# Encoder block on eight cores: a packed triangular inverse with two fills for one, and its side work moved between engines

## The chip, the cores and the metric

One Trainium2 chip, all eight of its cores, each with its own share of the work and no traffic between them. The metric is device microseconds of the slowest core for one launch. TensorE's clock is granted by the chip at one of two levels, 2.4 GHz (1.0 in the profile) or 1.2 GHz (0.5).

## The reference

A hybrid encoder block on a sequence of 512 tokens of width 1024, one layer, in float32.

```python
n = rms_norm(h, g_mix)
b_a, c_a, x_a, qkv, z, beta_f, beta_b, alpha_f, alpha_b, gate_a, gate_dn = split(n @ w_in)
y_a = c_a * dwconv_centred(b_a * x_a, conv_a)
q, k, v = split(silu(dwconv_centred(qkv, conv_qkv)))          # 4 heads of 128
o = gated_delta_rule(q, k, v, g_f, bt_f) + flip(gated_delta_rule(flip(q), ...))
y_dn = rms_norm(o, g_dn_norm) * silu(z)
h = h + (sigmoid(gate_a) * (y_a @ w_a_out) + sigmoid(gate_dn) * (y_dn @ w_dn_out)) @ w_o
h = h + square(relu(rms_norm(h, g_ffn) @ w_ff1)) @ w_ff2
h = h + sigmoid(rms_norm(h, g_ple) @ w_ple_gate) * (p @ w_ple_proj)
return rms_norm(h, g_final)
```

The delta rule works in chunks of 64 tokens. For each chunk and head it needs the inverse of a unit triangular 64x64 matrix, I + A, where A comes from the products of the keys, a decay between each two positions and a factor beta for each row.

## The kernel before

Each core makes the output of its own 64 tokens, but the scans need keys and values of all 512, so every core computes these for the whole sequence. Positions lie in eight chunks, two to a block of 128 partitions (NB = 4 blocks), in an order of the core's own: the chunks that come before it in the forward scan, its own chunk, and those that come before it in the backward scan. The own chunk takes part in both directions.

**Start.** The input is split in a high and a low part (n_hi, n_lo). The key and value weights come in eight tiles of 128 columns (kv tiles 0 to 7: four heads of keys, four of values); ScalarE makes the high part of a tile (kv_hi, L1095), VectorE or GpSimd the low part (kv_lo, L522), and TensorE adds three products per tile, input slice and half (L708 to L710): a kv unit is 6 matmuls, a tile 8 units. Each tile is normed (L1335), convolved on ScalarE and VectorE (L1101, L1338, L1339) and put through SiLU (L1103). The tuple VECTOR_SPLITS says which tiles' low parts are VectorE's; GpSimd has tiles 2 to 5.

**The matrix A.** The decays between positions are a product on TensorE (`decay`, L762) and an exponential on ScalarE. `factors` and `coefficients` multiply in beta by masks, the first group on VectorE, the second on GpSimd. `kk` makes the keys' products (L777) in pieces of 32x32 blocks, with the own half of columns first, and VectorE multiplies (L1449). `key_factors` and `make_k` multiply by minus one over the squared key length (L1454).

**The inverse.** It is kept packed: 32x32 blocks, 20 sets (four blocks of four heads, and the own chunk's backward direction as four more), in two groups of ten. `seed` makes the first level, and GpSimd makes all other levels by masks (`level_masked`, L568 and L570, into z_wide and a_wide). Then for levels 0 to 4: `grow` multiplies by the level and adds the identity on VectorE (L1466), `join` makes two products that ScalarE evacuates (L1145, L1147); `cross` and `cross2` join the two halves. Each of these products is `blocks`, 40 matmuls of 32x32 by 32 (L785). The profile counts a float32 matmul as two records, so such a product has 80; kv matmuls count once. A product needs the evacuation of the one before it in its group, so other work is put between.

**Around it.** `key_lengths` and `scan_columns` are chains of tiny VectorE operations for what follows. `decayed_keys` scales the keys for the maps, four operations of 128x512 on GpSimd (L1736).

**Maps and scan.** `maps` (L854) and `links` turn the inverses into one map per chunk, VectorE finishes these (L1509), and the scan applies them in turn: `base` (L887), `step` (L897), and at the end `own_out`, whose products with the kept states go through the helper `four` (L827).

**Dense work.** All other weights come as a stream of 63 slabs of 1 MB each, after four slabs of kv weights. The stream's order is the order of use. A slab lands in one of 14 slots: five of ring_a, which first hold the kv weights, six of ring_b, free only when all kv tiles are done (they lie over the input's parts), two of ring_c, free after the links, and a_wide, free late in the scan. SyncE issues the loads in order, each after the wait for its slot. A unit of a job is two matmuls of 64x512 (L996, four records), one for each of two panels; a job of one panel has one. Jobs 1 and 3 are halo rows (L1012). After a job come ScalarE's evacuation (`evac`), transposes (`turn`, L1036) and `finish`.

**The order.** `make_schedule` writes one list of steps, and each engine runs its own parts of the steps in that order. Kv units of tiles 4 to 7 and then dense steps stand in the list `dense`; `fill(n)` takes n units from it, `upto(step)` all up to a step. START_FILL, INVERSE_FILL, MAPS_FILL and SCAN_FILL are the numbers of units at the inverse's start, behind each of its products, behind each step of the maps, and behind each step of the scan.

```python
    upto(("tokens", KV_TILES - 1))
    upto(("finish", job_at("q") + 1))
```

These two lines stand between the inverse and the maps. In the order of before, the inverse's fills are all kv units, so the two lines bring in the first unit jobs, some 20 units, turns and all. Its loads are planned from the same list (LOADS, SLOT, FREED_BY).

Of the kernel before, what the change touches and what calls it, by code (L numbers as in the profile page):

```python
# [52 lines left out]
VECTOR_SPLITS = (0, 1, *range(H + 2, KV_TILES))  # L53
# [120 lines left out]
START_FILL, INVERSE_FILL, MAPS_FILL, SCAN_FILL = 3, 1, 1, 3  # L174
# [4 lines left out]
def make_schedule():  # L179
# [6 lines left out]
              4: {1: [("decay", 0), ("decay", 1), ("coefficients", 0), ("coefficients", 1)]}}  # L186
# [117 lines left out]
def encoder_block(nc, x_in, x_own, p_own, stream, cols_in, masks_in, out):  # L304
    with ExitStack() as ctx:
# [27 lines left out]
        k_cols = sb("k_cols", [P, 6, NB * H])  # L333
# [72 lines left out]
        off_c = c_lin[:, A_N:A_N + GROW * Q].rearrange("p (l n) -> p l n", l=GROW)  # L406
        n_c = [by_set(lin[:, i * X_N:(i + 1) * X_N]) for lin in (z_lin, a_lin) for i in range(LEVELS // 2)]
# [154 lines left out]

        def level_masked(eng, l):
# [6 lines left out]
            return eng.tensor_tensor(n_c[l][:, NB * H:], a_all[:, 0, :, half],  # L570
# [39 lines left out]

        def factors(eng, g, link):

            b_of, f_of = (beta[:, g * GB:(g + 1) * GB, d * H:(d + 1) * H] for d in (1, 0))
            eng.tensor_tensor(y[:, g], over(f_of, C), spread_over(inc_c[0]), ALU.mult)
            link(eng.tensor_tensor(ax[:, g], over(b_of, C), spread_over(inc_c[1]), ALU.mult))
            return eng.tensor_tensor(y[:, g], y[:, g], ax[:, g], ALU.add)
# [55 lines left out]
        def _(pe):  # L672
# [78 lines left out]
            def decay(g):  # L751
# [6 lines left out]
                for d in range(DIRS):  # L758
                    gates = flat(gate_x[d][:, g])
                    for x in range(2):  # L760
                        for t in range(4):
                            last = mm(bank(g, GH)[quarter(t), :, quarter(x)], strict[d][:, quarter(t)],  # L762
                                      gates[:, :, quarter(x ^ t % 2)], start=d + x == 0, stop=d + x == 2)
                last.then_inc(dsum_s, 1)

            def kk(g):
# [3 lines left out]
                def keys(i, t):  # L770
                    at = (g * GB + i // H) * P + t * Q
                    return k_t[:, i % H, at:at + Q]
# [292 lines left out]
        def _(act):  # L1065
# [89 lines left out]

            def maps(b):
# [115 lines left out]
            def final():  # L1272
# [6 lines left out]
                     "maps": maps, "base": base, "step": state_made, "o_norm": o_norm, "evac": evac, "row_norm": row_norm, "finish": finish, "final": final}  # L1279
# [6 lines left out]
        def _(dve):  # L1286
# [101 lines left out]
            def key_factors():  # L1388

                dve.wait_ge(ksq_s, NB * H)  # L1390
                sq, inv_sq, minus = k_cols[:, 0, :], k_cols[:, 4, :], k_cols[:, 5, :]
# [3 lines left out]
                link(V.tensor_scalar(minus, inv_sq, -1.0, None, ALU.mult))  # L1395
                for d in range(DIRS):
                    V.tensor_tensor(c1[:, :, d, :], beta[:, :, d * H:(d + 1) * H],
                                    inv_sq.rearrange("p (c h) -> p c h", c=NB), ALU.mult)
# [37 lines left out]
            def coefficients(g):  # L1436

                if g == 0:
                    dve.wait_ge(beta_s, 1)
                    dve.wait_ge(dsum_s, g + 1)  # L1440
                    factors(V, g, link).then_inc(coef_s[g], 1)
                dve.wait_ge(coef_s[g], 1)
                dve.wait_ge(dexp_s, g + 1)
                V.tensor_tensor(a_t[:, g], a_t[:, g], y[:, g], ALU.mult).then_inc(kdec_s[g], 1)

            def kk(g):
                dve.wait_ge(kk_s[g], 1)
                dve.wait_ge(kdec_s[g], 1)
                link(V.tensor_tensor(flat(a_t[:, g]), bank(g, GH), flat(a_t[:, g]), ALU.mult))  # L1449

            def make_k(g):

                minus = k_cols[:, 5, :].rearrange("p (b h) -> p b h", b=NB)[:, g * GB:(g + 1) * GB]
                link(V.tensor_tensor(a_t[:, g], a_t[:, g], over(minus, C), ALU.mult))  # L1454

            def seed():
# [4 lines left out]
                V.tensor_tensor(xt_c, n_c[0], ident32[:].unsqueeze(1).broadcast_to([P, SH, Q]), ALU.add).then_inc(seed_s, 1)  # L1461

# [203 lines left out]
            def final():  # L1666
# [5 lines left out]
                for i in range(2):  # L1672
# [6 lines left out]
                     "coefficients": coefficients, "kk": kk, "make_k": make_k,  # L1679
                     "seed": seed, "grow": grow, "cross": cross, "cross2": cross2, "maps": maps,  # L1680
# [8 lines left out]
        def _(pool):  # L1689
# [222 lines left out]
```

## Time and profile before

| what | value |
|---|---|
| runs shown | 385.82, 389.61, 390.23 us; median 389.61 |
| profiled execution | 383.68 us |
| its span, slowest core (3) | 381.9 us (all cores 371.5 to 381.9) |
| TensorE busy | 301.3 us, 79% of the span |
| VectorE, ScalarE, GpSimd busy | 116.1, 99.3, 49.0 us |
| mean granted clock, core 3 | 0.907 |
| DMA | 74.93 MB, mean 196 GB/s |

The rows below are of core 3 in that execution. Times are microseconds from the first instruction. A row of the timeline has the start, the duration, the engine, the line, what is written and read, the count, and in brackets the idle time before it and what ended it. Bracketed "issue" means that nothing which the profile shows was waited for.

### The profile page before, as it was taken

To read this page: it belongs to the slowest core of one execution; us is meant where nothing else is said; L and a number is where in the kernel's file an instruction comes from. 1 tells how busy PE (TensorE), PEld (TensorE's weight loads), DVE (VectorE), ACT (ScalarE), POOL (GpSimd) and SP (SyncE) were. 2 spreads that over 40 slices of the span, in tenths; PEclk is the share of its full clock that TensorE was granted. 3 is DMA by queue.
4 is the path that set the end of the run, shared out by engine and by line. 5 is a ranking of instruction groups with operands and counts; after the bars stand their busy time and mean duration, and the time that the engine had idled before them with its cause. 6 is when DMAs were issued, how large, how long until landed. Compare 5 with 4: busy or idle time off the path is not lost.

```text
span 381.9 us, 9618 instructions; the slowest of 8 cores (371.5 to 381.9 us)
## 1 busy us (share of the span) xinstructions
PE 301.3 (79%) x4398; PEld 191.6 (50%) x4398; DVE 116.1 (30%) x243; ACT 99.3 (26%) x206; POOL 49.0 (13%) x49
## 2 busy tenths in 40 slices
PE   0779989771858758777999899998889999575863
PEld 0769887660747647642546475553334333121233
DVE  1843576667222121132332721221111000000114
ACT  4722587243041020200232111152121120000132
POOL 0750242637300000010000040000000000000000
PEclk9976996986796898868999999999999999999985
DMA  7996130120003000049975395999999999999800
GB/s 198 314 328 149 71 113 0 25 92 0 6 3 113 5 3 5 3 152 320 347 308 199 148 358 172 320 319 333 326 354 343 343 348 348 348 319 335 352 2 27
DMA packets 15577, 74.93 MB, mean 196 GB/s; under 512 B 3632, under 2 KB 6320, under 8 KB 7088
## 3 DMA queue, kind: packets, MB, share of 16 engines
q1 hardware_dynamic: 15536, 74.31, 57.4%
q8 instruction: 35, 0.57, 0.6%
q14 instruction: 6, 0.05, 0.0%
HBM read 74.04 MB, written 0.26 MB: 195 GB/s over the span
## 4 chain that ended last, share of the span: by engine, by line
PE 63%; DVE 12%; DMA 11%; issue 8%; ACT 4%; SPq 1%; DVEq 0%; ACTq 0%
PE dense L996 24%; DMA ring_b<-stream 9%; PE extra L785 8%; PE dense L708 5%; PE dense L709 3%; PE dense L710 3%; DMA xn<-x_in 2%; PE dense L1036 2%; DVE n_lo L1307 2%; PE extra L887 2%; PE extra L854 2%; PE extra L897 2%; PE extra L827 1%; PE extra L762 1%; PE extra L721 1%
## 5 line engine op out<-in xcount | busy, mean ns | idle before, releaser
L708 PE MATMUL dense<-n_hi,kv_hi 128*128 128x264 f32 x128 | 45.9, 359 | 15.9 <-DVE kv_lo L522 12.9
L709 PE MATMUL dense<-n_lo,kv_hi 128*128 128x264 f32 x128 | 41.4, 323 | 0.1
L710 PE MATMUL dense<-n_hi,kv_lo 128*128 128x264 f32 x128 | 41.1, 321 | 0.0
L708 PEld LDWEIGHTS dense<-n_hi,kv_hi 128*128 128x128 f32 x128 | 28.7, 224 | 18.2 <-DVE kv_lo L522 13.1
L785 PE MATMUL extra<-ring_c 32*32 32x32 f32 x1440 | 18.7, 207 | 14.4 <-issue 14.4
L996 PE MATMUL dense<-ring_b,k_t 128*64 128x512 f32 x80 | 28.9, 596 | 1.0 <-issue 1.0
L709 PEld LDWEIGHTS dense<-n_lo,kv_hi 128*128 128x128 f32 x128 | 29.1, 227 | 0.5 <-issue 0.4
L710 PEld LDWEIGHTS dense<-n_hi,kv_lo 128*128 128x128 f32 x128 | 29.0, 227 | 0.0
L996 PE MATMUL dense<-ring_a,k_t 128*64 128x512 f32 x72 | 25.0, 595 | 2.0 <-ACT conv_t L1208 1.0
L996 PE MATMUL dense<-ring_b,k_tok 128*64 128x512 f32 x56 | 21.6, 596 | 4.9 <-DMA ring_b<-stream 4.9
L785 PEld LDWEIGHTS extra<-ring_c 32*32 32x32 f32 x1440 | 16.6, 119 | 17.1 <-issue 15.9
L1208 ACT ACTIVATE conv_t<-dense 128x512 f32<-128x512 f32 x12 | 7.2, 599 | 68.1 <-PE dense L996 63.7
L996 PE MATMUL dense<-ring_b,n_own 128*64 128x512 f32 x64 | 22.5, 609 | 0.0
L996 PE MATMUL dense<-ring_a,n_own 128*64 128x512 f32 x72 | 21.9, 675 | 0.0
L996 PE MATMUL dense<-ring_a,k_tok 128*64 128x512 f32 x48 | 19.2, 600 | 2.3 <-DMA ring_a<-stream 2.3
L1641 DVE TENSOR_TENSOR h_t<-h_t,dense 128x256 f32<-128x256 f32 x4 | 1.7, 417 | 48.6 <-PE dense L1036 48.6
L996 PEld LDWEIGHTS dense<-ring_a,k_t 128*64 128x64 f32 x72 | 7.6, 137 | 14.0 <-issue 12.8
L785 PE MATMUL extra<-ring_c,z_wide 32*32 32x32 f32 x320 | 4.7, 213 | 12.2 <-DVE ring_c L1466 8.8
L1036 PEld LDWEIGHTS dense<-masks,conv_t 128*128 128x128 f32 x56 | 6.2, 146 | 15.2 <-issue 6.5
L996 PEld LDWEIGHTS dense<-ring_b,k_tok 128*64 128x64 f32 x56 | 6.3, 137 | 15.0 <-issue 8.3
L1145 ACT ACTIVATE ring_c<-extra 128x320 f32<-128x320 f32 x8 | 3.5, 438 | 39.2 <-PE extra L785 39.2
L1036 PE MATMUL dense<-masks,conv_t 128*128 128x128 f32 x56 | 9.6, 297 | 5.0 <-ACT conv_t L1205 2.9
(309 smaller groups left out, 518.6 us busy)
## 6 DMA issues: line engine op xcount, KB each, us to landing
ring_a<-stream SPq DMA_DIRECT2D x28, 1024.0 KB, 14.1
ring_b<-stream SPq DMA_DIRECT2D x28, 1024.0 KB, 14.3
ring_c<-stream SPq DMA_DIRECT2D x7, 1024.0 KB, 13.2
a_wide<-stream SPq DMA_DIRECT2D x3, 1024.0 KB, 17.1
xn<-x_in SPq DMA_DIRECT2D x4, 528.0 KB, 9.1
ring_a<-stream SPq DMA_DIRECT2D x2, 512.0 KB, 9.3
masks<-masks_in SPq DMA_DIRECT2D x1, 800.0 KB, 12.6
h_t<-x_own SPq DMA_DIRECT2D x1, 256.0 KB, 12.4
```

What stands on the lines that cost most here:

```text
L708: mm(o, kv_hi[:, i % 2, w], n_hi[:, k, t], start=first_k, stop=False)
L709: mm(o, kv_hi[:, i % 2, w], n_lo[:, k, t], start=False, stop=False)
L710: last = mm(o, kv_lo[:, i % 2, w], n_hi[:, k, t], start=False, stop=last_k)
L721: last = mm(extra[half(e), 0, b * 16:(b + 1) * 16], xn[:, k, at:at + C], cols[:, C_W16 + k * 16:C_W16 + (k + 1) * 16], start=k + b == 0, s ...
L785: last = mm(compact_bank(at)[quarter(t ^ out_of), i - g * GS, :], lhs(i, quarter(t)), rhs(i, quarter(t)), start=True, stop=True)
L854: last = mm(at_head(at, half(e))(h), lhs[half(e), b * H + h, :], rhs[half(e), b, h, :], start=True, stop=True)
L887: last = mm(step_bank(n, h), k_tok[half(e), b, h, :], v_tok[half(e), b, h, :], start=h % 2 == 0, stop=n == 0 and h % 2 == 1)
L897: last = mm(step_bank(n, h), step_map[n][:, h, :], states[(n - 1) % 2][:, h, :], start=False, stop=h % 2 == 1)
L996: last = mm(dense[half(e), j % 2, :], x, weights(*at), start=first_k, stop=last_k)
L1036: last = nc.tensor.transpose(turned(j)[:, i * P:(i + 1) * P], src, ident)
L1208: A(tok_sb[:, j % 2, :], dense[:, j % 2, :], ACT.Copy).then_inc(evac_s, 1)
L1307: V.scalar_tensor_tensor(n_lo[:, k, :], xn[:, k, :], gain(k), n_hi[:, k, :].bitcast(F32), ALU.mult, ALU.subtract).then_inc(nlo_s, 1)
```

## The change

VectorE makes the low parts of all kv tiles. Two units of fill stand behind every product of the inverse in place of one, four in place of three at its start, two in place of three behind a scan step. As the inverse has 24 places for fills, it now takes all kv units and most of the first unit jobs in. The other levels are made by VectorE, one at a time, behind each level's `grow`; key lengths and scan columns come behind the first product, and the decayed keys are made by ScalarE after the third level. The factors of beta by masks are gone: one column per position (minus_c1) holds minus beta over the squared length for the direction of its chunk, and the own chunk's other direction is a product of its own (a_own). `kk` and `decay` make both halves in one matmul, by a view with the halves swapped, and `blocks` leaves out the half of the four own sets that nothing reads.

```diff
-VECTOR_SPLITS = (0, 1, *range(H + 2, KV_TILES))
+VECTOR_SPLITS = tuple(range(KV_TILES))
...
-START_FILL, INVERSE_FILL, MAPS_FILL, SCAN_FILL = 3, 1, 1, 3
+START_FILL, INVERSE_FILL, MAPS_FILL, SCAN_FILL = 4, 2, 1, 2
...
-              4: {1: [("decay", 0), ("decay", 1), ("coefficients", 0), ("coefficients", 1)]}}
+              4: {1: [("decay", 0), ("decay", 1)]}}
...
     s += [("key_factors",), ("make_k", 0), ("make_k", 1), ("seed",)]
-    upto(("kv_conv", H))
-    s += [("key_lengths",), ("scan_columns",), ("decayed_keys",)]
     fill(START_FILL)
     for l in range(GROW):
         for what in ("grow", "join") if l else ("grow",):
             for g in range(GROUPS):
                 s.append((what, g, l))
                 fill(INVERSE_FILL)
+                if l == 0 and g == 0:
+                    s += [("key_lengths",), ("scan_columns",)]
+            if what == "grow":
+                s.append(("level", l + 1))
+        if l == 2:
+            s.append(("decayed_keys",))
...
-            return eng.tensor_tensor(n_c[l][:, NB * H:], a_all[:, 0, :, half],
+            return eng.tensor_tensor(n_c[l][:, NB * H:], a_own[:, :, half],
...
             def decay(g):
-                    for x in range(2):
-                        for t in range(4):
-                            last = mm(bank(g, GH)[quarter(t), :, quarter(x)], strict[d][:, quarter(t)],
-                                      gates[:, :, quarter(x ^ t % 2)], start=d + x == 0, stop=d + x == 2)
+                    for t in range(4):
+                        last = mm(bank(g, GH)[quarter(t)].rearrange("p i (x n) -> p i x n", x=2), strict[d][:, quarter(t)],
+                                  own_half_first(gates, t % 2), start=d == 0, stop=d == 1)
...
             def kk(g):
                 for i in range(GH):
-                    for x in range(2):
-                        for t in range(4):
-                            last = mm(bank(g, GH)[quarter(t), i, quarter(x)], keys(i, t), keys(i, t ^ x), start=True,
-                                      stop=True)
+                    for t in range(4):
+                        keys = k_t[:, i % H:i % H + 1, (g * GB + i // H) * P + t // 2 * C:][:, :, 0:C]
+                        last = mm(bank(g, GH)[quarter(t), i:i + 1].rearrange("p i (x n) -> p i x n", x=2),
+                                  keys[:, 0, quarter(t % 2)], own_half_first(keys, t % 2), start=True, stop=True)
...
             def blocks(g, at, lhs, rhs, out_of=0, rhs_of=0):
-                    for t in range(4):
+                    for t in range(4) if i < NB * H else (2, 3):
...
+            def decayed_keys():
+
+                act.wait_ge(scol_s, 1)
+                act.wait_ge(kcopy_s, H)
+                act.wait_ge(dsum_s, GROUPS)
+                for b in range(NB):
+                    for h in range(H):
+                        last = A(k_run[:, b, h, :], k_tok[:, b, h, :], ACT.Copy, scale=run[:, 2, b, h:h + 1])
+                    last.then_inc(krun_s, 1)
...
             def key_factors():
-                link(V.tensor_scalar(minus, inv_sq, -1.0, None, ALU.mult))
...
+                link(last)
+                for d in range(DIRS):
+                    last = V.tensor_tensor(minus_c1[:, d], c1[:, :, d, :], over(small_cols(C_ROW + d * NB, NB), H), ALU.mult)
+                link(last)
+                link(V.scalar_tensor_tensor(minus_c1[:, DIRS], minus_c1[:, 0], -1.0, minus_c1[:, 1], ALU.mult,
+                                            ALU.subtract))
+                link(V.tensor_scalar(minus_c1[:, 0, 0, :], c1[:, 0, 1, :], -1.0, None, ALU.mult))
...
             def make_k(g):
-                minus = k_cols[:, 5, :].rearrange("p (b h) -> p b h", b=NB)[:, g * GB:(g + 1) * GB]
-                link(V.tensor_tensor(a_t[:, g], a_t[:, g], over(minus, C), ALU.mult))
+                if g == 0:
+                    link(V.tensor_tensor(a_own, a_t[:, 0, 0], over(minus_c1[:, 0, 0, :], C), ALU.mult))
+                link(V.tensor_tensor(a_t[:, g], a_t[:, g], over(minus_c1[:, DIRS, g * GB:(g + 1) * GB, :], C), ALU.mult))
...
+            def level(l):
+
+                level_masked(V, l).then_inc(n_s, 1)
...
-            def seed():
-
-                pool.wait_ge(seed_s, 2)
-                pool.wait_ge(maskc_s, 1)
-                for l in range(1, LEVELS):
-                    level_masked(G, l).then_inc(n_s, 1)
-
-            def decayed_keys():
-
-                pool.wait_ge(scol_s, 1)
-                pool.wait_ge(kcopy_s, H)
-                for b in range(NB):
-                    G.tensor_tensor(k_run[:, b], k_tok[:, b], over(run[:, 2, b, :], P), ALU.mult).then_inc(krun_s, 1)
```

By the list that the changed `make_schedule` writes, counted out: the kv tiles end behind grow of level 3 in the first group, the dense work goes on from there in the inverse as far as the first unit of job 4, the maps' fills reach job 6, the scan's end job 7. In the order of before, the inverse ends with the last kv unit, the maps begin within job 2, and the scan's end lies at the first unit of job 7.

## Rows read from the trace of the kernel before

**Rows 1.** The page, part 2: mean DMA share in tenths, 40 slices of 9.55 us.

```profile
DMA  7996130120003000049975395999999999999800
```

**Rows 2.** Table of stretches, core 3: busy time of each engine, granted clock, DMA share.

```profile
82.00:95.00 13.00, 4.87 (x172) 4.31 (x172) 9.61 (x25) 5.09 (x6) 9.97 (x11) 0.65 0.01 1
...
110.00:130.00 20.00, 15.01 (x637) 13.31 (x637) 4.21 (x7) 3.57 (x7) 0.00 (x0) 0.74 0.17 57
...
215.00:254.00 39.00, 37.74 (x219) 22.18 (x220) 10.01 (x24) 7.42 (x16) 4.58 (x6) 1.00 0.84 292
...
316.00:353.00 37.00, 26.53 (x112) 8.22 (x111) 0.69 (x1) 0.60 (x1) 0.00 (x0) 1.00 1.00 337
```

**Rows 3.** The chain of waits from 95 to 170 us: shares by line.

```profile
by line: PE extra L785 38.4%; issue 29.4%; PE dense L708 12.6%; PE dense L709 8.0%; PE dense L710 7.5%; PE extra L739 2.2%; DVE kv_lo L522 1.6%; DVE ring_c L1487 0.9%; DVE z_wide L1479 0.8%; DVE ring_c L1466 0.5%; DVE own_x L1485 0.0%
```

**Rows 4.** Timeline of TensorE, 103 to 108 us, kv matmuls between left out.

```profile
103.06 0.59 PE L785 MATMUL extra<-ring_c 32*32 32x32 f32 x46 [1.12 <-issue]
...
104.51 0.85 PE L785 MATMUL extra<-ring_c 32*32 32x32 f32 x76
...
106.90 0.94 PE L785 MATMUL extra<-ring_c 32*32 32x32 f32 x84 [1.54 <-issue]
```

**Rows 5.** Queue of instructions (packets, MB, share); a small load (count, KB, us).

```profile
q8 instruction: 35, 0.57, 0.6%
...
dirs_c<-masks_in SPq DMA_DIRECT2D x8, 24.0 KB, 10.5
```

**Rows 6.** Timeline around the second level's start, and one convolution tap later.

```profile
84.71 1.71 POOL L568 TENSOR_TENSOR z_wide<-ring_c 128x512 f32<-128x512 f32 x1
...
85.34 1.64 DVE L1339 SCALAR_TENSOR_TENSOR conv_t<-sq_x,cols,conv_t 128x512 f32<-128x512 f32 x1
...
94.08 1.23 DVE L522 TENSOR_TENSOR kv_lo<-ring_a,kv_hi 128x1024 fp32r<-128x1024 f32 x1
...
95.85 1.29 PE L785 MATMUL extra<-ring_c,z_wide 32*32 32x32 f32 x80 [8.81 <-DVE ring_c L1466]
...
109.76 0.75 DVE L1339 SCALAR_TENSOR_TENSOR conv_t<-sq_x,cols,conv_t 128x512 f32<-128x512 f32 x1
```

**Rows 7.** Timeline of the keys' products.

```profile
71.49 2.37 PE L777 MATMUL extra<-k_t 128*32 128x32 f32 x233
...
75.86 0.39 PE L777 MATMUL extra<-k_t 128*32 128x32 f32 x23 [2.00 <-issue]
```

**Rows 8.** The chain of waits in the maps: four ScalarE operations of 128x128.

```profile
192.30 1.15 ACT v_tok L1167 x4
```

**Rows 9.** Timeline of TensorE: kv matmuls, a product of blocks, a halo step, dense units.

```profile
77.04 0.29 PE L708 MATMUL dense<-n_hi,kv_hi 128*128 128x264 f32 x1
...
78.49 0.28 PE L708 MATMUL dense<-n_hi,kv_hi 128*128 128x264 f32 x1
...
143.95 1.29 PE L785 MATMUL extra<-ring_c,a_wide 32*32 32x32 f32 x80
...
178.50 1.06 PE L1012 MATMUL dense<-ring_a,sig_d 128*32 128x512 f32 x8
...
179.50 3.65 PE L996 MATMUL dense<-ring_a,n_own 128*64 128x512 f32 x16
```

**Rows 10.** Chain: inverse's end, maps' start, scan's output; timeline of SyncE: six loads.

```profile
167.73 0.79 PE extra L785 x38
...
187.39 1.89 PE extra L854 x32
...
253.27 1.02 PE extra L827 x8
...
165.14 4.90 SPq L638 DMA_DIRECT2D ring_b<-stream  x6
```

**Rows 11.** The chain of waits in the scan: two steps.

```profile
226.90 1.09 PE extra L897 x8
...
230.94 1.09 PE extra L897 x8
```

More of the change, by code:

```diff
@@ L332, in encoder_block @@
         c1 = sb("c1", [P, NB, DIRS, H])
-        k_cols = sb("k_cols", [P, 6, NB * H])
+        k_cols = sb("k_cols", [P, 5, NB * H])
+        minus_c1 = sb("minus_c1", [P, DIRS + 1, NB, H])
         k_sq = sb("k_sq", [P, NB * H])
@@ L561, in quarter, with own_half_first @@
             return slice(t * Q, (t + 1) * Q)
+        def own_half_first(m, h):
+            halves = m.rearrange("p i (x n) -> p i x n", x=2)
+            return halves[:, :, ::-1] if h else halves
         def level_masked(eng, l):
@@ L609, in tiles @@
             return a[:, i * H:(i + 1) * H, :]
[L611 to L616, printed above, removed]
         block = ctx.enter_context(nc.Block())
@@ L1278, in _ @@
                      "gate_sums": gate_sums, "key_lengths": key_lengths, "decay": decay, "join": join, "cross": cross,
-                     "maps": maps, "base": base, "step": state_made, "o_norm": o_norm, "evac": evac, "row_norm": row_norm, "finish": finish, "final": final}
+                     "decayed_keys": decayed_keys, "maps": maps, "base": base, "step": state_made, "o_norm": o_norm, "evac": evac, "row_norm": row_norm, "finish": finish, "final": final}
             for what, *at in SCHEDULE:
@@ L1394, in key_factors @@
                 link(V.reciprocal(inv_sq, sq))
-                link(V.tensor_scalar(minus, inv_sq, -1.0, None, ALU.mult))
                 for d in range(DIRS):
-                    V.tensor_tensor(c1[:, :, d, :], beta[:, :, d * H:(d + 1) * H],
-                                    inv_sq.rearrange("p (c h) -> p c h", c=NB), ALU.mult)
+                    last = V.tensor_tensor(c1[:, :, d, :], beta[:, :, d * H:(d + 1) * H],
+                                           inv_sq.rearrange("p (c h) -> p c h", c=NB), ALU.mult)
+                link(last)
[5 more added lines that the diff above has]
+                link(V.tensor_scalar(minus_c1[:, 0, 0, :], c1[:, 0, 1, :], -1.0, None, ALU.mult))
             def key_lengths():
@@ L1434, in spread @@
                                 .broadcast_to([P, GB, H, C]), ALU.mult).then_inc(gx_s[g], 1)
[L1436 to L1444, printed above, removed]
             def kk(g):
                 dve.wait_ge(kk_s[g], 1)
-                dve.wait_ge(kdec_s[g], 1)
+                dve.wait_ge(dexp_s, g + 1)
                 link(V.tensor_tensor(flat(a_t[:, g]), bank(g, GH), flat(a_t[:, g]), ALU.mult))
             def make_k(g):
-                minus = k_cols[:, 5, :].rearrange("p (b h) -> p b h", b=NB)[:, g * GB:(g + 1) * GB]
-                link(V.tensor_tensor(a_t[:, g], a_t[:, g], over(minus, C), ALU.mult))
+                if g == 0:
+                    link(V.tensor_tensor(a_own, a_t[:, 0, 0], over(minus_c1[:, 0, 0, :], C), ALU.mult))
+                link(V.tensor_tensor(a_t[:, g], a_t[:, g], over(minus_c1[:, DIRS, g * GB:(g + 1) * GB, :], C), ALU.mult))
             def seed():
@@ L1678, in _ @@
                      "key_factors": key_factors, "key_lengths": key_lengths, "scan_columns": scan_columns, "spread": spread,
-                     "coefficients": coefficients, "kk": kk, "make_k": make_k,
-                     "seed": seed, "grow": grow, "cross": cross, "cross2": cross2, "maps": maps,
+                     "kk": kk, "make_k": make_k,
+                     "seed": seed, "level": level, "grow": grow, "cross": cross, "cross2": cross2, "maps": maps,
                      "links": links, "base": base, "step": state_made, "own_qk": own_qk_, "rows": rows, "own_q": own_q_,
@@ L1743, in spread @@
                                 .broadcast_to([P, GB, H, C]), ALU.mult).then_inc(gx_s[g], 1)
-            def coefficients(g):
-                if g == 1:
-                    pool.wait_ge(beta_s, 1)
-                    pool.wait_ge(dsum_s, g + 1)
-                    factors(G, g, link).then_inc(coef_s[g], 1)
             def finish(t):
@@ L1776, in halo_make @@
                 G.tensor_tensor(halo_sel[:, 2:4], halo_sum[:], halves[1][:, 0:2], ALU.mult).then_inc(halo_s, 1)
-            parts = {"squares": squares, "split": split, "compact_masks": compact_masks, "seed": seed, "decayed_keys": decayed_keys,
-                     "coefficients": coefficients, "spread": spread, "halo_make": halo_make, "finish": finish}
+            parts = {"squares": squares, "split": split, "compact_masks": compact_masks,
+                     "spread": spread, "halo_make": halo_make, "finish": finish}
             for what, *at in SCHEDULE:
```

6 lines of the change are left out of this document (2 added, 4 removed).

## The prediction

> **What bounds the kernel now.** I read the busy shares by slice first, then the table of stretches, then the chain of waits stage by stage, then the timeline at the two places where TensorE stands still. The DMA row shows two regimes [rows 1]: nearly nothing from slice 10 to 17 (86 to 162 us), and a saturated stream from about 239 us to slice 38 (363 us). The weight stream is idle while the packed inverse runs and is the limit at the end. The table says the same [rows 2]: from 82 to 95 us TensorE is busy 4.87 of 13 us at a granted clock of 0.65; from 215 to 254 (the scan) it is busy 37.74 of 39; from 316 to 353 it is busy 26.53 of 37 and the stream runs at 337 GB/s, 3.1 us for a slab of 1 MB.
>
> Inside the inverse the chain names TensorE's small products and "issue", 29.4% of 75 us, which is 22 us in which nothing that the profile shows is waited for [rows 3]. The timeline gives the shape [rows 4]: 46 block matmuls, a kv unit of 6, 76 block matmuls, then 1.54 us of nothing. That is 128 matmuls with 128 weight loads, 256 instructions, from gap to gap, and the resumptions lie 3.84 us apart (103.06 to 106.90). The instruction queue moves 35 packets in the run [rows 5], and 2 times 4398 TensorE instructions over 35 is 251 for a packet. So I read the gaps as code loading: one packet for some 256 instructions, at best every 3.9 us (call this F). From 95.85 to 168.5 us [rows 6, 10] the schedule holds 2240 block matmul records, 20 kv units and two turns, 4736 instructions or 18.5 packets; 18.5 x 3.9 is 72.2, and the stretch is 72.7 us long. What is filled in beside the blocks is therefore nearly free until a packet holds 3.9 us of work.
>
> The Trainium skill ("Runtime: NRT & Kernel Launch", instruction fetch mechanics) has code streamed in blocks of 256 instructions and calls the cost of crossing a block mostly hidden. The block size agrees with the spacing above; "hidden" does not agree with 22 us of gaps. Taken at its word the gaps would have another cause and would stay: the first rival below.
>
> **The change, part by part.**
>
> *Low weight parts on VectorE.* Tiles 2 to 5 move from GpSimd, each 1.23 us on VectorE [rows 6], 4.9 us in all. Those for tiles 2 and 3 come in stretches where VectorE waits for TensorE's kv tiles; the one for tile 4 goes ahead of the gate spreads and the one for tile 5 into the place of the removed coefficient products. I cost them at 0; if the cover were gone, 1.2 us for tile 4.
>
> *Coefficients gone, keys' products in wider pieces.* kk shrinks from 256 records of 32 columns to 128 of 64. It took 2.37 and 0.39 us with a gap of 2.00 between [rows 7]; with one packet's worth of instructions the gap goes and about 2.5 us are left: -2.3. The decay products have half the instructions and the same columns: 0 (between -2.5 and +2.5). The key factors gain about four tiny operations and a 128x256 product, +1.1. The seed is then ready about 1.2 us earlier.
>
> *The first product.* Today the second level waits 8.81 us for a VectorE evacuation [rows 6] that is queued behind the key lengths, the scan columns and the low weights of tile 6. These run beside GpSimd's level masks (84.71, 1.71 us): a convolution tap takes 1.64 us there and 0.75 elsewhere. After the change GpSimd is empty here and the key lengths and scan columns come behind the first evacuation, but still ahead of the second group's. Forward from the seed at 81 us: convolution of tile 4 (pieces of 0.75) and its SiLU to 85.5, ScalarE's high part of tile 6 to 86.6, VectorE's low part to 87.9, first evacuation 88.4, key lengths 89.5, scan columns 91.4, second evacuation 91.9, the level mask that VectorE now makes (0.97) 92.9. The level starts at 93.0 instead of 95.85: **-2.9**, the 1.2 above within it. The later level masks come behind an evacuation and more than 8 us ahead of their use: 0. The decayed keys become 16 ScalarE operations; four like them take 1.15 us [rows 8], so 4.6 us, and the convolution of tile 7 stands behind them; TensorE has 3.6 us of other work before it needs that tile's turn, so 1 to 2 us of waiting, counted below.
>
> *The inverse with two units per product.* Prices [rows 9]: 80 block records 1.29 us with their start-up, 15 ns each in a row; twelve kv records from 77.04 to 78.49, so 0.73 for a unit of six; four dense units of two panels in 3.65, 0.91 to 0.94 each; a halo step 1.0. The second group loses the unused halves of four sets: 64 records for 80. From the second level on 2016 block records are left. By the new order the kv tiles run out at grow of level 3; until there: 944 blocks (14.1), 17 kv units (12.4), two turns of tokens (1.3), 27.8 us of work, 2108 instructions, 8.2 packets, 32.1 us by F. So 32.0. After it: 1072 blocks (16.1), 16 dense units (15.0), one single-panel unit (0.5), 6 halo steps (6.0), two job turns (1.4), two turns of tokens (1.3), 40.3 us of work in 9.4 packets (36.7 by F). Work exceeds F, so the gaps should nearly vanish; with 2 us of waits it is 42.5. Now the weight stream runs beside it: all kv tiles done at 125 us free six slots that are today issued at 165.14 [rows 10]. What F is under a full stream the trace doesn't show. From below it stays 3.9; each instruction packet took 0.6% x 16 x 381.9 / 35 = 1.05 us [rows 5], and from above a 24 KB load behind others took 10.5 us to land [rows 5]. A small transfer on a queue of its own is nearer to the first; I take 4.7 per packet, 44.5 us. Maps then begin at 93 + 32 + 44.5 = 169.5, where today the inverse's last blocks end at 168.5 and the dense units that follow it last until 187.4 [rows 10]. 187.4 - 169.5 is 17.9: the 2.9 above and **-15.0** more.
>
> The Trainium skill ("DMA: Bandwidth & Descriptors", arbitration) says that each DMA engine takes turns between queues a packet at a time, so a fetch would wait behind weight packets. That speaks against the change; it is the second rival. No run here shows it yet.
>
> *Maps and scan.* From maps to the scan's end the new order lacks 6 two-panel units, 4 halo steps and a single-panel unit, and has 5 other units and a turn: -5.8 -4.0 -0.5 +4.7 +0.6 = -5.0; the scan is bound by TensorE (37.74 of 39 us), and steps have followed each other 4.04 us apart with only 1.87 us of fill [rows 11], which is what two fills leave. Some 0.6 us of turns go to shorter waits. **-5.6**. Today the scan's output reaches its products through `four` at 253.3 [rows 10]; then at 253.3 - 2.9 - 15.0 - 5.6 = 229.8.
>
> *The end.* From there to the end it is 128.6 us today. Five units fewer: -4.7. Slabs: 63 dense ones; today the last lands at 363, so 63 - 110/3.1 = 27.5 have landed at 253. In the new order 18 slabs are used up by the scan's end and 14 slots are full: 31 to 32 landed. 31.5 x 3.1 = 98 us of stream, then the 19 us that follow the last landing today: 117. TensorE alone: 128.6 - 4.7 - 10.5 (its idle time from 316 to 353) = 113. With some of both, 118: **-10.6**.
>
> Sum: 2.9 + 15.0 + 5.6 + 10.6 = 34 us. Span 381.9 becomes 348, the profiled execution 383.7 becomes 349.7. That execution lies 5.9 us under the median of 389.6; I carry the difference over: **355.6 us**.
>
> **Rivals.**
> 1. *The gaps stay and the fills cost their full time.* For: nothing in the trace names the gaps' cause. Against: their spacing in instructions. Work 27.8 + 40.3, gaps 22.1 x 2016/2240 = 19.9, sum 88 for 76.5, so 11.5 us more than forecast: 367 us.
> 2. *Code loading collides with the weight stream, and the kernel is slower.* Place: the 9.4 packets from 125 us to maps. For: saturated engines, and 10.5 us for a small load. Against: a 1 us packet on its own queue. At F = 10.5 it adds 9.4 x 5.8 = 54 us: 410. It eats the whole gain from F = 8.3 on. Halfway (F 7.5 to 8.2) it comes out within 2%: 382 to 389.
> 3. *VectorE takes over the inverse.* For: it gets 4.9 us of low weights, 4.9 us of level masks, and stays in order. Were the key lengths and scan columns as slow as beside GpSimd, the second level would start 2 us later, and each of the three convolutions that it takes ahead of a second group's evacuation could cost its four pieces of 0.75: 2 + 9 = 11, 367 us. Against: it is busy 4.21 of 20 us inside the inverse today [rows 2].
> 4. *Better than forecast.* No loading penalty and a fuller clock in the stretch that has 0.65 now: 347.
>
> **How the numbers follow.** Forecast 0.50, rival 1 0.22, rival 3 0.12, better 0.05, rival 2 slower 0.06, its halfway case 0.05. The range runs from 342 (rival 4's 347 less 2.5 for the decay products, and less 2.5 if the packets of the inverse's first part have little gap left) to 375 (rival 1's 367 with 0.8 us more for each of the 9.4 packets), which leaves out rival 2. Faster by over 2% 0.89, within 2%, about what a measurement here can tell from no change, 0.05, slower 0.06.
>
> **What would show it.** Right: the wait of 8.81 us at the second level shrinks to about 6; issue in the inverse falls from 22 us to under 10; maps begin near 170; the six loads issue near 125; the stream is full at the scan's end. Wrong: issue gaps of 1.5 us still at every 128 matmuls (rival 1); gaps longer than 3 us once the loads run (rival 2); TensorE waiting for ring_c or z_wide from VectorE at each level (rival 3).

## The result and the profile after

The changed kernel takes 373.63 us (371.44 to 374.3) against 388.4 for the one before (385.82 to 390.23): ratio 0.9615, 95% interval 0.9539 to 0.969. That is 15 us where 34 were forecast. The sign holds and the time lies in the range, the size does not come out. In some executions the cores of one die run at a lower clock and end later; the ratios leave these out, and so do the times given for experiments 3 and 12, while the other medians count all.

The page of the changed kernel, slowest core (the DMA row has 40 slices of 9.3 us, the queue row packets, MB and share):

```profile
span 372.5 us, 8822 instructions; the slowest of 8 cores (358.1 to 372.5 us)
...
PEclk9967999986898967859889999998999999989985
DMA  7996330300300699711553339999799999999700
...
q8 instruction: 31, 0.51, 0.6%
```

The stream now starts in slice 14 (121 us), as forecast, where [rows 1] has nothing of it until slice 18. It is full for some 30 us, on average more than half empty from 158 to 223 us, and full from there to about 350 us. From the second slice of the full part to the one right behind it the granted clock is 0.5 to 0.8.

Core 3 has a span of 362.0 us here, 2 us under the median of the eight; its stretches, columns as in [rows 2]:

```profile
119.00:176.00 57.00, 44.70 (x1212) 20.13 (x1213) 12.80 (x26) 10.31 (x22) 1.01 (x5) 0.89 0.69 226
176.00:212.00 36.00, 34.47 (x300) 21.77 (x299) 15.47 (x40) 7.90 (x26) 4.08 (x6) 0.99 0.45 170
212.00:239.00 27.00, 27.00 (x169) 16.86 (x168) 7.00 (x12) 6.75 (x12) 0.00 (x0) 1.00 0.98 306
239.00:343.00 104.00, 89.68 (x425) 34.17 (x423) 10.94 (x30) 15.09 (x31) 0.00 (x0) 0.97 0.97 326
```

These are the inverse after the last kv tile, the maps, the scan, and the dense rest. In the first, TensorE stands still for 12 of 57 us although it has twice the fill. Its chain and its timeline say on what (chain: start, duration; pieces of issue under 0.2 us left out):

```profile
126.14 1.53 issue
...
131.02 3.89 issue
...
140.04 2.00 issue
...
147.00 1.90 issue
...
153.76 0.70 issue
...
170.92 1.45 issue
```

```profile
127.68 0.96 PE L784 MATMUL extra<-ring_c 32*32 32x32 f32 x87 [1.53 <-issue]
...
134.91 1.33 PE L784 MATMUL extra<-ring_c 32*32 32x32 f32 x100 [3.89 <-issue]
136.18 3.56 PE L995 MATMUL dense<-ring_a,n_own 128*64 128x512 f32 x8
...
142.04 0.72 PE L784 MATMUL extra<-ring_c,a_wide 32*32 32x32 f32 x61 [2.00 <-issue]
...
148.90 0.28 PE L784 MATMUL extra<-ring_c,a_wide 32*32 32x32 f32 x5 [1.90 <-issue]
```

The same gaps as in [rows 4], but the resumptions lie 7.2, 7.1 and 6.9 us apart, not 3.84. More work lies between than there, but it does not fill that time: TensorE works 3.3, 5.1 and 5.0 us of it and stands still for the rest. The row of dense units in the middle shows the second loss: eight records in 3.56 us, where [rows 9] has sixteen in 3.65. The granted clock is 0.53 there, behind the gap of 3.89 us, and 1.0 in [rows 9].

The trace also has the packets of the instruction queue, 16 KB each, and they say what ends these gaps. On this core they start at 125.37, 132.52, 139.74 and 146.50 us and take 1.32, 0.91, 0.91 and 0.91 us; TensorE resumes 1.0 to 1.5 us after each has landed. The same holds on all cores: from the second level to the maps TensorE has 88 gaps of over 0.8 us marked "issue" in the kernel before, 63 here and 106 in experiment 3 below, and every one ends 0.9 to 1.6 us after such a packet. A packet itself takes about 1 us in all three, 2.1 at most. So the gaps are waits for code, and what grows beside the stream is the time ahead of a packet, not the packet.

To compare stages I take, in each core's trace, the first block product of the second level, the last kv matmul, the first product of the maps (the helper's line 854, later 853), the products with the last scan state and the end, and from these the median of the eight cores. The prediction was worked out on core 3, the slowest of the kernel before.

| us, median of cores | before | after | change | forecast |
|---|---|---|---|---|
| start to second level | 90.8 | 85.1 | -5.7 | -2.9 |
| second level to maps | 88.2 | 92.7 | +4.5 | -15.0 |
| maps to the scan's output | 68.3 | 63.3 | -5.0 | -5.6 |
| scan's output to end | 129.7 | 123.1 | -6.6 | -10.6 |
| span | 377.0 | 364.2 | -12.8 | -34 |

### The profile page after: what moved, and what is told of

It reads as the page before. It is cut to its first block, busy times and chain, and to the rows that moved or that the text cites. A ratio compares the mean times of both kernels' runs of the same rounds, so it can differ in the third digit from the quotient of the medians.

```text
span 372.5 us, 8822 instructions; the slowest of 8 cores (358.1 to 372.5 us)
## 1 busy us (share of the span) xinstructions
PE 304.3 (82%) x3998; PEld 187.4 (50%) x3998; DVE 116.0 (31%) x256; ACT 104.8 (28%) x223; POOL 21.6 (6%) x28
## 4 chain that ended last, share of the span: by engine, by line
PE 62%; DVE 13%; DMA 11%; issue 8%; ACT 4%; SPq 0%; DVEq 0%; ACTq 0%
PE dense L995 27%; DMA a_wide<-stream 8%; PE extra L784 7%; PE dense L712 3%; PE dense L714 3%; DMA xn<-x_in 2%; PE dense L713 2%; PE dense L1035 2%; PE extra L853 2%; DVE n_lo L1316 2%; PE extra L886 2%; PE dense L1011 2%; DVE kv_lo L528 2%; PE extra L896 2%; PE extra L826 1%
## 5 line engine op out<-in xcount | busy, mean ns | idle before, releaser
L712 PE MATMUL dense<-n_hi,kv_hi 128*128 128x264 f32 x128 | 43.9, 343 | 15.0 <-DVE kv_lo L528 12.6
L995 PE MATMUL dense<-ring_b,n_own 128*64 128x512 f32 x72 | 27.8, 649 | 0.0
L995 PE MATMUL dense<-ring_b,k_t 128*64 128x512 f32 x88 | 26.0, 596 | 1.0 <-issue 1.0
L995 PE MATMUL dense<-ring_a,n_own 128*64 128x512 f32 x72 | 26.5, 764 | 0.0
L995 PE MATMUL dense<-ring_a,k_t 128*64 128x512 f32 x80 | 21.6, 596 | 2.0 <-ACT conv_t L1217 1.0
L995 PE MATMUL dense<-ring_b,k_tok 128*64 128x512 f32 x56 | 19.9, 629 | 2.3 <-DMA ring_b<-stream 2.3
L1476 DVE TENSOR_TENSOR ring_c<-extra,ident 128x320 f32<-128x320 f32 x10 | 4.9, 488 | 44.8 <-PE extra L784 44.8
L995 PE MATMUL dense<-ring_a,k_tok 128*64 128x512 f32 x40 | 14.0, 646 | 2.6 <-DMA ring_a<-stream 2.6
L528 DVE TENSOR_TENSOR kv_lo<-ring_a,kv_hi 128x1024 fp32r<-128x1024 f32 x8 | 11.5, 1437 | 12.1 <-ACT kv_hi L1094 12.1
L1035 PE MATMUL dense<-masks,conv_t 128*128 128x128 f32 x56 | 10.1, 307 | 5.0 <-ACT conv_t L1214 2.9
L1035 PEld LDWEIGHTS dense<-masks,conv_t 128*128 128x128 f32 x56 | 6.5, 151 | 14.7 <-issue 5.8
L1316 DVE SCALAR_TENSOR_TENSOR n_lo<-xn,cols,n_hi 128x528 fp32r<-128x528 f32 x8 | 10.6, 1369 | 7.5 <-ACT n_hi L1075 7.5
```

The costliest lines, as they stand in the source:

```text
L528: return eng.tensor_tensor(lo, kv_weights(i), hi.bitcast(F32), ALU.subtract)
L712: mm(o, kv_hi[:, i % 2, w], n_hi[:, k, t], start=first_k, stop=False)
L995: last = mm(dense[half(e), j % 2, :], x, weights(*at), start=first_k, stop=last_k)
L1035: last = nc.tensor.transpose(turned(j)[:, i * P:(i + 1) * P], src, ident)
L1316: V.scalar_tensor_tensor(n_lo[:, k, :], xn[:, k, :], gain(k), n_hi[:, k, :].bitcast(F32), ALU.mult, ALU.subtract).then_inc(nlo_s, 1)
```

## The experiments

The theory to test: TensorE's code comes in packets of 256 instructions; by itself one comes every 3.9 us, and every 6 to 7 while the weight stream is full; in the change this eats what the fills bring. The main rival: the gaps belong to the products, whatever the stream does, and the fills simply cost their time.

**1. The fills alone**, in the kernel before.

```diff
-START_FILL, INVERSE_FILL, MAPS_FILL, SCAN_FILL = 3, 1, 1, 3
+START_FILL, INVERSE_FILL, MAPS_FILL, SCAN_FILL = 4, 2, 1, 2
```

> The kernel before with the changed fill numbers alone (4, 2, 1, 2). Collision theory (instruction packets come 6.6 us apart instead of 3.9 while the weight stream is full): the second level starts as before (median core 90.8 us), the inverse with the dense units in it takes about 96 us to the maps, so maps start some 8 us later than before; scan and end give back 5 and 6 us: about 385 us, within 2% of before. If the fills alone carry the change's gain: 374 us. If the other parts carry it: 388 us or more.

387.8 us against 388.58; ratio 1.0024 (0.9963 to 1.0085): nothing. On the median core the maps start at 195.1 us, 16 later than before where 8 were expected, and the scan and the end give back 11 of these. The dense work has mostly moved.

**2. The rest alone**: the changed kernel with the line above undone.

> The changed kernel with the old fill numbers (3, 1, 1, 3). Collision theory: the weight stream does not run in the inverse, packets stay 3.9 us apart, 4290 instructions make 16.8 packets or 65 us from the second level (85 us) on, maps start near 172 us on the median core, which is before the changed kernel's 178; then the old scan and end: some 6 us faster than before, 381 us. If the fills carry the gain: 388 us. If the fills cost more than they bring: 372 us or less.

374.53 us, ratio 0.9689 (0.9587 to 0.9791): the changed kernel's time without its fills. On the median core the maps start at 168.0 us, ten before the changed kernel's, and what follows takes 15 us longer in the profiled execution. So what the change gains is not the fills' doing, neither by themselves nor on top of the rest: they cost about what they bring. It was faster than the 381 us expected, with the maps 4 us earlier.

**3. A stream beside the old inverse.** The kernel before, with the dead input loaded again and again:

```diff
             for s in LOADS[SLOTS_A:]:
+                if FREED_BY[s] == "kv" and not again:
+                    again.append(s)
+                    sp.wait_ge(nown_s, 1)
+                    sp.wait_ge(kv_s, H + 1)
+                    for r in range(AGAIN):
+                        for i in range(4):
+                            sp.wait_ge(x_in_s[i], 16 * (r + 1))
+                            sp.dma_start(xn[:, 2 * i:2 * i + 2, :], x_in[:, 2 * i:2 * i + 2, :]).then_inc(x_in_s[i], 16)
+                    for i in range(4):
+                        sp.wait_ge(x_in_s[i], 16 * (AGAIN + 1))
                 load(s)
```

> The kernel before, with the input loaded five more times over its own dead place while the inverse runs (20 loads of 528 KB, some 31 us of full stream); all arithmetic is as before. Collision theory: while these loads run, the issue gaps lie 6.6 us apart instead of 3.9 and are 3 to 5 us long, the inverse takes about 12 us longer, 400 us. If the gaps do not depend on the stream: 388 us, gaps of 1.5 us every 3.9 us throughout.

404.89 us against 382.98 to 388.07 for the kernel before. The chain of its slowest core (start, duration), and its row of the DMA's share in slices of 10.1 us, give place and size:

```profile
122.89 4.21 issue
...
130.48 2.93 issue
...
137.04 2.99 issue
...
143.51 3.64 issue
...
164.22 1.50 issue
...
168.02 1.52 issue
...
171.83 1.26 issue
```

```profile
DMA  7997020300009995007998295899999999999500
```

While the loads run (slices 13 to 16), the resumptions are 6.3, 6.6 and 7.1 us apart; once they are done, 3.8 and 3.6. No instruction of TensorE was changed. On the median core the last kv unit ends 14.7 us later. This shows the collision by itself, and the rival falls: the gaps do depend on the stream. The Trainium skill ("DMA: Bandwidth & Descriptors", queues, rings and completion order) has each DMA engine take turns between queues a packet at a time. By that a fetch would wait behind packets of the other queue, and the trace agrees: the instruction packets still take about 1 us, but start 6.3 to 7.2 us apart on this core from 118 to 145 us.

**4. The loads paced.** In the changed kernel, each load of ring_b after the first waits for one more product of levels 3 and 4:

```diff
                 if by == "kv":
                     sp.wait_ge(kv_s, KV_TILES)
+                    paced.append(s)
+                    at = {2: (gap_s[1], 4), 3: (join_s[1], 6), 4: (gap_s[0], 5), 5: (join_s[0], 7), 6: (join_s[1], 8)}
+                    if len(paced) in at:
+                        sp.wait_ge(*at[len(paced)])
```

> The changed kernel with the loads of the six slots of ring_b spread over the second half of the inverse, the second to sixth each behind a product of levels 3 and 4 instead of all at once. Collision theory: the stream is full for less than half of the second half, issue gaps there shrink from about 13 us in sum to about 7, maps start 6 us earlier, 367 us. If the gaps do not depend on the stream: 374 us, gaps as in the changed kernel.

368.56 us, ratio 0.9546 (0.9357 to 0.9734), maps at 173.9 us on the median core for 177.8: 3.9 earlier of the 6 expected. The interval overlaps the changed kernel's, so the gain in time is not shown by this run alone.

**5. The loads at need**, with another table of waits:

```diff
+                    at = {2: (join_s[0], 7), 3: (join_s[1], 7), 4: (gap_s[1], GROW + 2)}
```

> The changed kernel with the second and third load of ring_b issued only behind level 4's first joins, and the other three behind the inverse's last product: three slabs (some 9 us of stream) run beside the inverse instead of ten. Collision theory: issue gaps after the last kv tile fall to about 5 us in sum, maps start 2 to 4 us earlier than with the paced loads (median core 170 to 172 us), and the stream, which stands half idle in the maps, makes up for the late loads: 364 to 367 us. If the late loads are not made up, maps start early but the last slab lands no earlier than in the changed kernel: 372 us or more.

364.61 us, ratio 0.9474 (0.941 to 0.9538), maps at 171.3. The blocks now end at 163.3 on the median core, for 175.0, but then TensorE waits for the slab of its last fill (timeline of core 3):

```profile
165.71 1.94 PE L1001 MATMUL dense<-ring_b,n_own 128*64 128x512 f32 x2 [4.22 <-DMA ring_b<-stream]
```

**6. Between the two.**

```diff
+                    at = {2: (join_s[0], 6), 3: (join_s[1], 7), 4: (gap_s[0], GROW + 1), 5: (gap_s[1], GROW + 2)}
```

> As the version with loads at need, but the second load behind the first group's join of level 3, the fourth behind the first group's cross and the rest behind the last product, so that the inverse's last units do not wait for their slab (8 us between the last block and the maps there). Collision theory: gaps stay near 8 to 9 us in sum, the wait for the slab goes, maps start 2 to 4 us earlier (median core 167 to 169 us), 361 to 363 us. If the earlier fourth load costs in gaps what it saves in waiting: 365 us.

359.82 us (358.19 to 361.6), ratio 0.9334 (0.9274 to 0.9394): 14 us under the changed kernel, or 11 by the two ratios, most of what the change gained itself, from when five loads are issued. It was better than expected. Maps start at 162.6 us on the median core. Core 3 has the same products as above, at the same places in its code; the second fence is the page's DMA row, slices of 8.9 us:

```profile
126.03 0.96 PE L790 MATMUL extra<-ring_c 32*32 32x32 f32 x87 [0.19 <-issue]
...
129.97 1.31 PE L790 MATMUL extra<-ring_c 32*32 32x32 f32 x100 [0.60 <-issue]
...
134.91 0.72 PE L790 MATMUL extra<-ring_c,a_wide 32*32 32x32 f32 x61 [1.46 <-issue]
...
138.75 0.28 PE L790 MATMUL extra<-ring_c,a_wide 32*32 32x32 f32 x5 [0.53 <-issue]
```

```profile
DMA  7998430300300240064999999999999999999500
```

The pieces with 87, 100, 61 and 5 records, which stand first behind a gap, follow each other by 3.9, 4.9 and 3.8 us; in the changed kernel it was 7.2, 7.1 and 6.9. The table of stretches, core 3, shows what that is worth: in the same 57 us TensorE gets through 1328 records, not 1212, its busy time goes from 44.70 to 52.24 us and its clock from 0.89 to 1.00:

```profile
119.00:176.00 57.00, 52.24 (x1328) 27.45 (x1327) 17.70 (x35) 14.22 (x36) 5.08 (x11) 1.00 0.46 159
```

**7. Units moved from the scan to the maps**, on top of that: MAPS_FILL 2, SCAN_FILL 1.

> The version before this with two units behind each step of the maps and one behind each step of the scan, in place of one and two: the same work, slabs used up earlier. If the stream's idle half in the maps is what the end lacks: 2 to 4 us faster than that version, 358 to 361 us, fewer slabs left at the scan's end. If the scan's steps then wait for their copies or the maps for theirs, nothing is gained: 362 us or more.

359.79 us, ratio 0.9317 (0.9264 to 0.937): no difference to the version before it. On the median core the maps take 11 us longer and the scan 11 us less, and the last slab lands at the same time (332.7 and 332.5 us). The half idle stream in the maps is not what the end lacks.

**8. All quarters of the own sets made.**

```diff
-                    for t in range(4) if i < NB * H else (2, 3):
+                    for t in range(4):
```

> The changed kernel with all four quarters of the own sets' blocks made again: 240 block matmul records more, 480 instructions, 3.6 us of matmul work at 15 ns. Code loading theory: 1.9 packets more at 3.9 to 6.6 us each, maps start 7 to 12 us later, 381 to 385 us. If TensorE's work counts and not its code: 3 to 4 us later, 377 us.

378.81 us, ratio 0.9773 (0.968 to 0.9866): 5 us later than the changed kernel, maps 5.7. That is between the two expectations and tells them not apart. It does give a rough price of the edit: leaving these blocks out is worth about a third of the gain, though the two intervals touch.

**9. The chain at its old place**, key lengths and scan columns in front of the first evacuation.

```diff
+    upto(("kv_conv", H))
+    s += [("key_lengths",), ("scan_columns",)]
-    fill(START_FILL)
+    fill(START_FILL - 1)
...
-                if l == 0 and g == 0:
-                    s += [("key_lengths",), ("scan_columns",)]
```

> The changed kernel with key lengths and scan columns back in front of the first evacuation (and the last unit and convolution of kv tile 4 in front of them, as before). VectorE does the same work before the second level may start, only in another order: if that theory holds, the second level starts within 1 us of the changed kernel's (median core 85 us) and the time is 374 us, so that the earlier start is the empty GpSimd's and the shorter factors' doing. If the place of the chain made the gain: the second level starts 3 to 6 us later, 377 us or more.

373.1 us, ratio 0.9681 (0.9619 to 0.9744), second level at 84.6 us. Moving the chain is worth nothing: the level's mask on VectorE comes behind the chain in both orders, and TensorE waits for that mask.

**10. Levels back on GpSimd**: its old `seed` again, and no `level` on VectorE.

> The changed kernel with the five later levels made by GpSimd again, right behind the seed, as before. If GpSimd beside VectorE is what slowed the stretch before the second level: that level starts 2 to 4 us later than in the changed kernel (median core 87 to 89 us for 85), though VectorE has one mask less to make, 376 us. If not: 84 us, since that mask is gone, and 373 us.

372.13 us, ratio 0.9628 (0.9546 to 0.971). Timeline of VectorE, core 3, first in the changed kernel, then here:

```profile
74.27 0.75 DVE L1348 SCALAR_TENSOR_TENSOR conv_t<-sq_x,cols,conv_t 128x512 f32<-128x512 f32 x1
...
78.90 0.17 DVE L1421 TENSOR_SCALAR k_cols<-k_cols 128x16 f32<-128x16 f32 x1
...
82.17 0.28 DVE L581 TENSOR_TENSOR z_wide<-ring_c 128x128 f32<-128x128 f32 x1
```

```profile
75.10 1.65 DVE L1348 SCALAR_TENSOR_TENSOR conv_t<-sq_x,cols,conv_t 128x512 f32<-128x512 f32 x1
...
81.41 1.20 DVE L1421 TENSOR_SCALAR k_cols<-k_cols 128x16 f32<-128x16 f32 x1
...
84.91 0.89 DVE L1476 TENSOR_TENSOR ring_c<-extra,ident 128x320 f32<-128x320 f32 x2
```

The contention is real: 0.75 becomes 1.65, 0.17 becomes 1.20, and on the median core the second group's evacuation ends at 86.2 us for 84.2. But the first group no longer waits for a mask on VectorE and starts its second level at 81.1 us on the median core, 4 us earlier (1 of it already at the first block), where 84 or 87 to 89 were expected; with it the second group's product starts earlier too, at 86.3 us for 89.2. The last kv unit falls at 120.4 us in this version and at 120.9 in the changed one. The earlier start does not move what comes behind: from the second level to the last kv unit the gaps sum to 7.9 us here and to 5.5 in the changed kernel, as they would if code loading sets the pace there.

**11. Low parts on VectorE alone**, in the kernel before.

> The kernel before with the low parts of all kv tiles on VectorE and nothing else. The prediction's cost of 0: within 1% of before, the keys' products start at the same time. If VectorE's 4.9 us stand on the path to the decays: 1 to 3 us later there, 388 to 391 us.

380.9 us, ratio 0.9885 (0.9802 to 0.9969): 1% faster, not 0. The decay products start at 55.3 us on the median core instead of 58.0, and the stages behind keep their length (second level to the last kv unit 66.7 and 66.8 us). The changed kernel and its versions above and below share this edit; their decay products start at 55.6 to 57.6 us on the median core, those of the three kernels without it at 57.9 to 58.5. So an earlier start is in the change too, by 0.6 us in its own profiled execution and by 1.5 in the median version. What in the first 55 us makes it was not tried.

**12. Half slabs at the end.**

```diff
-                sp.dma_start(slab(s), stream[s]).then_inc(slab_s[SLOT[s]], 16)
+                part = slice(0, SLAB // 2 if LOADS.index(s) >= len(LOADS) - 32 else SLAB)
+                sp.dma_start(slab(s)[:, part], stream[s][:, part]).then_inc(slab_s[SLOT[s]], 16)
```

> The changed kernel with only the first half of each of the last 32 slabs loaded (the other half of the weights is what the slot held before, so that part of the products is left out of the computation); every matmul stays. If the stream sets the end: from the scan's output to the end it takes what TensorE needs, 113 us by the prediction in place of 123 on the median core, 363 us. If TensorE and its chains set the end and the stream only keeps up: 372 us.

358.7 and 361.69 us, where 363 was expected if the stream sets the end and 372 if not; the changed kernel takes 373.63. On the median core it takes 109.2 us from the scan's output to the end where the changed kernel takes 123.1. The table of stretches of core 5, from the scan's output to the last landing and from there:

```profile
245.00:319.00 74.00, 69.63 (x355) 27.44 (x354) 9.34 (x26) 13.65 (x28) 0.00 (x0) 0.98 0.73 224
319.00:357.00 38.00, 26.60 (x140) 12.96 (x136) 7.08 (x22) 6.73 (x13) 0.00 (x0) 0.77 0.02 7
```

With a stream that is done 38 us ahead of the end, TensorE and its chains need 109 us. So in the changed kernel the stream sets the end, by 14 us.

## Why the prediction was wrong

**The step that failed is F beside the weight stream.** The prediction bounded it by 3.9 and 10.5 us and took 4.7, "a small transfer on a queue of its own is nearer to the first". It is 6 to 7: 7.1 in the changed kernel's rows, 6.3 to 7.1 in experiment 3. What grew is the time ahead of a packet, of which its own 1.05 us told nothing. With it the inverse's second part, from the last kv unit to the maps, took 56.9 us on the median core, not 44.5. That is its second rival, at a size between the halfway case (F from 7.5) and nothing, and for as long as the stream is full, some 30 us, not for all 9.4 packets; its sign, gaps over 3 us once the loads run, is there with 3.89. The gaps sum to 12.5 us where the forecast had 4.2 (44.5 less 40.3 of work). The work itself takes 44.4 us where 40.3 was priced: behind the gaps comes the half clock, which no term had, with dense units at twice their price right behind a gap of 3.89 us.

That this is the cause is shown from both sides: loads of another 11 MB put beside the old inverse make it 14.7 us longer, and the same work with the weight loads spread out (experiment 6) does the second part in 43.5 us, 3.3 of gaps and 40.2 of work. Without most of the collision the term was right. The maps then start at 162.6 us, and the prediction's own terms on the median core give 90.8 - 2.9 + 32 + 44.5 = 164.4; that this sum is met too is luck, as the second level starts 5 us before its 87.9 and the inverse's first part takes 4 us more than its 32.

That the measured time lies in the range is luck as well. The upper end came from the first rival, gaps that do not depend on the stream, with slightly longer packets; the second rival, which came true in part, was left out of it. The third, VectorE taking over the inverse, did not appear: of the gaps of over 0.35 us from the second level to the maps, 17.4 us on the median core are issue and 0.8 a wait for VectorE.

**The baseline.** The prediction set the new inverse against core 3, where the second level to the maps takes 91.5 us. On the median core it is 88.2. 3 us of the forecast gain were that core's own lateness.

**The inverse's first part** took 35.8 us for 32.0: gaps (those over 0.35 us) sum to 5.5 us on the median core, near the 4.2 that the forecast had (32.0 - 27.8); the rest is work at a clock below full, 0.83 on core 3:

```profile
83.00:119.00 36.00, 30.04 (x1031) 27.71 (x1023) 10.72 (x18) 13.12 (x30) 0.00 (x0) 0.83 0.10 33
```

The forecast had priced this part at the full clock, from rows that stand at it.

**The first product** gained 5.7 us, not 2.9, and for other reasons than those given. The order of the chain, which the prediction put first, is worth nothing (experiment 9). GpSimd's contention is there, but taking the masks to VectorE puts a mask in front of the level in its place, and with the masks back on GpSimd the level starts 2.8 us sooner behind the first block (experiment 10). The decays start 0.6 us earlier. From there to the first block 2.7 us are gained, where 1.2 was forecast: 8.1 to 7.4 from the decays to the first kk record, 11.0 to 9.0 from there on. From the first block to the second level it is 2.4; which of the parts make this no run separates.

**Maps and scan**: -5.0 for -5.6; the counted units hold.

**The end**: -6.6 for -10.6. The failed term is the stream's 98 us, 31.5 slabs at 3.1 us. On the median core the last slab lands 103.7 us after the scan's output. By the packets' sizes 32.2 of 63 slabs were still to come, so 30.8 had landed, not 31.5: in the scan the stream is at 0.98 and 306 GB/s, and slots come free faster than it fills them. That is worth 2 us. The other 4 are the price of a slab, 3.2 us: from 239 to 343 us the table has 326 GB/s, where the forecast took 3.1 us from a stretch at 337. That TensorE alone would need 113 was near (109.2).

**The cost of 0 for the low parts** was wrong, to the good side: 1% by themselves (experiment 11).

## What to carry to other kernels

Where TensorE runs hundreds of tiny matmuls, count instructions, not work: the pace here was one packet of 256 in 3.9 us, and what lay between was nearly free up to that. Then look at what else moves at that time: a prefetch that starts earlier is only a gain if nothing small and urgent shares the DMA engines with it. Issuing five loads when they are needed, and not when their slot is free, brought 11 to 14 us beyond the change, and it is the version to keep.

## What was not expected of the hardware

Code loading is not hidden in this kernel: 16.3 us of gaps on the median core from the second level to the last kv unit of the kernel before, one per 256 instructions. Beside a full stream the same packets come 6.3 to 7.2 us apart in the rows shown. The Trainium skill ("Runtime: NRT & Kernel Launch", instruction fetch mechanics) has code fetched in blocks of 16 KB, 256 instructions, and calls the cost of crossing a block mostly hidden. The block size agrees with the 16 KB packets of the trace; "hidden" does not agree with the gaps, and the measurement decides.

The granted clock falls where the gaps are: 0.89 on core 3 from 119 to 176 us in the changed kernel, 1.00 in the same stretch with the loads spread. In experiment 3 the means of the two dies are 0.844 and 0.894, for 0.919 and 0.921 in the kernel before.
